# Gathering the second expert table 16 rows behind the first instead of 32, with activations and weights per head

**Profile.** One profiled execution on the slowest core, in us unless ns is written; L12 is line 12 of the kernel. 1 busy time (PEld: TensorE's weight loads), 2 busy tenths in 40 slices (PEclk: granted clock), 3 DMA queues, 4 the chain that ended last, 5 costly groups with the idle time before them and its releaser, 6 DMA issues.

```text
span 1659.2 us, 20640 instructions
## 1 busy us (share of the span) xinstructions
PE 1498.1 (90%) x8231; PEld 1054.1 (64%) x8231; DVE 1051.8 (63%) x1833; ACT 536.3 (32%) x757; POOL 522.2 (31%) x580
## 2 busy tenths in 40 slices
PE   5999999999999999999999998878777778987788
PEld 4977999879787999889777687322222223432234
DVE  3376655445485655453898689867676767675454
ACT  3445544344343544343413212221212121112111
POOL 3100000000000000000000045677777777777771
PEclk9999999999999999999999999999999999999999
DMA  9767656768665655564432679999999999999993
GB/s 360 268 235 287 253 182 206 260 204 316 254 220 184 244 178 194 188 220 144 144 124 79 235 287 417 419 419 419 419 420 419 419 420 419 419 419 419 419 419 161
DMA packets 116121, 485.76 MB, mean 293 GB/s; under 512 B 13520, under 2 KB 14224, under 8 KB 99648
## 3 DMA queue, kind: packets, MB, share of 16 engines
q0 software_dynamic: 78144, 281.10, 42.0%
q1 hardware_dynamic: 37888, 203.44, 33.8%
HBM read 483.39 MB, written 1.08 MB: 292 GB/s over the span
## 4 chain that ended last, share of the span: by engine, by line
PE 29%; POOL 13%; DMA 12%; DVE 9%; issue 5%; ACT 1%; POOLq 0%; DVEq 0%; ACTq 0%
PE G L1066 10%; PE G L1077 10%; POOL late L601 7%; DMA arena<-in_peer_u,mod 5%; POOL mod L601 3%; PE M L1699 2%; PE G L1550 2%; POOL arena L601 2%; POOL ybuf L601 2%; DMA arena<-in_peer_v,mod 2%; DMA mod<-in_peer_v,mod 2%; DMA late<-in_peer_u,mod 1%; DVE mod L2622 1%; DVE late L2622 1%; DMA late<-in_peer_v,mod 1%
## 5 line engine op out<-in xcount | busy, mean ns | idle before, releaser
L1805 DVE TENSOR_TENSOR wlo<-ring,whi 128x2048 fp32r<-128x2048 f32 x118 | 270.4, 2292 | 256.0 <-ACT whi L623 255.5
L623 ACT ACTIVATE whi<-ring 128x2048 fp32r<-128x2048 f32 x118 | 225.9, 1914 | 343.4 <-PE G L1077 187.7
L1699 PE MATMUL M<-late,cB 128*128 128x512 f32 x480 | 234.2, 614 | 50.2 <-DMA late<-in_peer_v,mod 50.1
L2622 DVE SCALAR_TENSOR_TENSOR late<-late,small,G 128x1024 f32<-128x1024 f32 x128 | 162.4, 1279 | 104.8 <-DMA late<-in_peer_u,mod 104.8
L1699 PEld LDWEIGHTS M<-late,cB 128*128 128x128 f32 x480 | 82.8, 189 | 199.6 <-DMA late<-in_peer_v,mod 134.9
L990 ACT ACTIVATE cB<-consts,mod 128x128 f32<-128x128 f32 x240 | 90.2, 398 | 361.1 <-PE M L1699 357.5
L1699 PE MATMUL M<-mod,cB 128*128 128x512 f32 x240 | 119.1, 622 | 30.3 <-DMA mod<-in_peer_v,mod 27.7
L601 POOL DMA_INDIRECT late<-in_peer_u,mod x128 | 121.8, 951 | 43.2 <-issue 34.8
L601 POOL DMA_INDIRECT late<-in_peer_v,mod x128 | 122.5, 957 | 39.1 <-issue 32.0
L555 POOL DMA_DIRECT2D gate_rows<-mod x8 | 4.6, 579 | 393.7 <-DVE mod L1903 393.7
L1699 PEld LDWEIGHTS M<-mod,cB 128*128 128x128 f32 x240 | 41.9, 192 | 104.8 <-DMA mod<-in_peer_v,mod 68.8
(11 more groups left out here) (448 smaller groups left out, 2464.3 us busy)
## 6 DMA issues: line engine op xcount, KB each, us to landing
ring<-in_wpack SPq DMA_DIRECT2D x180, 1024.0 KB, 5.3
mod<-in_wpack SPq DMA_DIRECT2D x8, 1024.0 KB, 8.6
late<-in_wpack SPq DMA_DIRECT2D x4, 1024.0 KB, 20.7
mod<-gate_rows POOLq DMA_DIRECT2D x8, 256.0 KB, 4.3
late<-in_peer_u,mod POOLq DMA_INDIRECT x128, 11.4
late<-in_peer_v,mod POOLq DMA_INDIRECT x128, 11.6
xs<-in_x SPq DMA_DIRECT2D x1, 1024.0 KB, 13.3
arena<-in_wsT POOLq DMA_DIRECT2D x1, 1024.0 KB, 11.1
```

The lines of the kernel that those rows point to most:

```text
L623: nc.scalar.activation(whi[:, q % 2, :], ring[:, SLOT[raw], :], ACT.Copy).then_inc(hi_done, 1)
L1699: ins = nc.tensor.matmul(M[:, nb, :], diags[:, k % DIAGS, :], rowbufs[g % GBUF][:, nb, :], start=(n == 0), stop=(n == NSEL - 1))
L1805: V.tensor_tensor(wlo[:, q % 2, :], ring[:, SLOT[raw], :], whi[:, q % 2, :].bitcast(F32), ALU.subtract).then_inc(raw_free[SLOT[raw]], 1)
L2622: V.scalar_tensor_tensor(out=row, in0=row, scalar=rstd[:, t:t + 1], in1=G[:, t, :, :], op0=ALU.mult, op1=ALU.mult, accum_out=dots[:, t, n: ...
```

**Timings so far.**

| what | before |
|---|---|
| time of the profiled execution | 1661.04 us |
| its span | 1659.2 us |
| median of three runs | 1657.4 us |
| TensorE busy | 1498.1 us, 90% of the span |
| VectorE busy | 1051.8 us, 63% |
| ScalarE busy | 536.3 us, 32% |
| GpSimd busy | 522.2 us, 31% |
| moved by DMA | 485.76 MB; in the queue of the gathers 281.10 MB |
| GB/s in the slices (41.5 us each) from the 25th to the last but one | 417 to 420 |
| GB/s in the last slice | 161 |
| line 1699, second table's rows on TensorE (`late` buffers) | 480 matmuls, 234.2 us busy |

**Computes.**

```python
sc = jnp.einsum('bshcd,hckd->bshck', q, sub_keys)
sv, si = lax.top_k(sc, PEER_TOPK)
...
top_s, top_j = lax.top_k(cand_s, PEER_TOPK)
eidx = jnp.take_along_axis(cand_i, top_j, axis=-1)
gate = jax.nn.softmax(top_s.astype(jnp.float32), axis=-1).astype(h.dtype)
...
def one_block(args):            # 128 tokens
    xt, et, gt = args
    u = expert_u[et]
    v = expert_v[et]
    act = jax.nn.gelu(jnp.einsum('tnd,td->tn', u, xt)) * gt
    return jnp.einsum('tn,tnd->td', act, v)
```

**Change tried.** The order of the gathers changes: row n of the second table now follows row n + 16 of the first, across steps and tiles, where it followed row n + 32. The activation and the weight are made for 16 rows (one head) at a time, twice in each step. On ScalarE the activation of the first head and the second exponential move around the copies of the scores. At the end 16 rows of the second table stand alone instead of 32, and VectorE takes every other one of those 16. Work between the two tiles is put at other rows.

```diff
@@ -39,6 +39,7 @@
 HALF = 2048
 GBUF = 16
 EARLY_ROWS = 6
+LAG = 16
 HEADS = 2
 SLICE = HEADS * PK
 SLICES = H // HEADS
@@ -171,15 +172,15 @@
     return f"raw_free{SLOT[h]}", USE[h] + 1
 
 
-GATHERS = [(kind, q // SLICES, q % SLICES * SLICE + n) for step in range(STEPS + 1) for n in range(SLICE)
-           for kind, q in ((0, step), (1, step - 1)) if 0 <= q < STEPS]
+GATHERS = [(kind, i // NSEL, i % NSEL) for step in range(TT * NSEL + LAG)
+           for kind, i in ((0, step), (1, step - LAG)) if 0 <= i < TT * NSEL]
 PLACE = {row: g for g, row in enumerate(GATHERS)}
 
 
 def by_pe(row):
 
     kind, t, n = row
-    return kind == 1 and not (t == TT - 1 and n >= NSEL - SLICE and n % 2 == 0)
+    return kind == 1 and not (t == TT - 1 and n >= NSEL - LAG and n % 2 == 0)
 
 
 READ = [sum(not by_pe(row) for row in GATHERS[:g + 1]) for g in range(len(GATHERS))]
@@ -971,16 +972,16 @@
                 v = topv[:, q % SLICES * HEADS:(q % SLICES + 1) * HEADS, :]
                 nc.scalar.activation(v, v, ACT.Exp).then_inc(sem("gate_exp"), 1)
 
-            def expert_gelu(q):
+            def expert_gelu(q, part):
                 t, s = divmod(q, SLICES)
-                act.wait_ge(sem("row_read"), READ[PLACE[0, t, (s + 1) * SLICE - 1]])
-                n = slice(s * SLICE, (s + 1) * SLICE)
+                n = slice(s * SLICE + part * LAG, s * SLICE + (part + 1) * LAG)
+                act.wait_ge(sem("row_read"), READ[PLACE[0, t, n.stop - 1]])
                 nc.scalar.activation(actv[:, t, n], dots[:, t, n], ACT.Gelu_apprx_tanh).then_inc(sem("gelu"), 1)
 
-            def spread(q, first=0, last=SLICE):
+            def spread(q, first, last):
 
                 t, s = divmod(q, SLICES)
-                act.wait_ge(sem("weighted"), q + 1)
+                act.wait_ge(sem("weighted"), 2 * q + first // LAG + 1)
                 for n in range(s * SLICE + first, s * SLICE + last):
                     if not by_pe((1, t, n)):
                         continue
@@ -1024,25 +1025,25 @@
                         expert_columns()
                 elif e == 3:
                     gate_exp(0)
-                elif e == 5:
-                    gate_exp(1)
                 elif e in (6, 7):
                     sub_scores(e - 4)
+            expert_gelu(0, 0)
+            gate_exp(1)
             for q in range(SLICES, STEPS):
-                if q == 6:
-                    expert_gelu(0)
                 sub_scores(q)
             for q in range(STEPS):
+                if q:
+                    expert_gelu(q, 0)
                 if 0 < q < STEPS - 1:
                     gate_exp(q + 1)
-                if q:
-                    expert_gelu(q)
                 if q == SLICES:
                     spread(q, 0, DIAGS)
                     embed_square(0)
-                    spread(q, DIAGS)
+                    spread(q, DIAGS, LAG)
                 else:
-                    spread(q)
+                    spread(q, 0, LAG)
+                expert_gelu(q, 1)
+                spread(q, LAG, SLICE)
                 if q == SLICES + 1:
                     embed_sigmoid(0)
             embed_square(TT - 1)
@@ -2625,7 +2626,7 @@
             def expert_sum(t, n):
 
                 row = row_in((1, t, n))
-                if n == NSEL - SLICE:
+                if n == NSEL - LAG:
                     ins = V.tensor_scalar(T[:, :, :], row, actv[:, t, n:n + 1], None, ALU.mult)
                 else:
                     dve.wait_ge(sem("row_read"), READ[PLACE[1, t, n - 2]])
@@ -2633,18 +2634,20 @@
                                                  op0=ALU.mult, op1=ALU.add)
                 ins.then_inc(sem("row_read"), 1)
 
-            def expert_weights(q):
+            def expert_weights(q, part):
 
                 t, s = divmod(q, SLICES)
                 h, n = slice(s * HEADS, (s + 1) * HEADS), slice(s * SLICE, (s + 1) * SLICE)
-                dve.wait_ge(sem("gate_exp"), q + 1)
-                link(V.tensor_reduce(gsum[:, h], topv[:, h, :], AX_X, ALU.add))
-                link(V.reciprocal(grec[:, h], gsum[:, h]))
-                link(V.tensor_tensor(gateT[:, t, n].rearrange("p (h k) -> p h k", h=HEADS), topv[:, h, :],
-                                     bcast(grec[:, h], 2, PK), ALU.mult))
-                dve.wait_ge(sem("gelu"), q + 1)
+                if part == 0:
+                    dve.wait_ge(sem("gate_exp"), q + 1)
+                    link(V.tensor_reduce(gsum[:, h], topv[:, h, :], AX_X, ALU.add))
+                    link(V.reciprocal(grec[:, h], gsum[:, h]))
+                    link(V.tensor_tensor(gateT[:, t, n].rearrange("p (h k) -> p h k", h=HEADS), topv[:, h, :],
+                                         bcast(grec[:, h], 2, PK), ALU.mult))
+                n = slice(s * SLICE + part * LAG, s * SLICE + (part + 1) * LAG)
+                dve.wait_ge(sem("gelu"), 2 * q + part + 1)
                 V.tensor_tensor(actv[:, t, n], actv[:, t, n], gateT[:, t, n], ALU.mult).then_inc(sem("weighted"), 1)
-                dve.wait_ge(sem("weighted"), q + 1)
+                dve.wait_ge(sem("weighted"), 2 * q + part + 1)
 
             def peer_done(t):
 
@@ -2704,20 +2707,22 @@
             first_heads()
             for q in range(STEPS):
                 t, s = divmod(q, SLICES)
-                if q == SLICES + 1:
-                    peer_done(0)
                 for n in range(SLICE):
                     if n in (0, 8, 16) and q + 1 < STEPS:
                         choose(q + 1, n // 8)
-                    if (q, n) == (5, 12):
+                    if n == LAG:
+                        expert_weights(q, 0)
+                    if (q, n) == (4, 18):
+                        peer_done(0)
+                    elif (q, n) == (4, 28):
                         embed_norm(0)
-                    elif (q, n) == (5, 20):
+                    elif (q, n) == (5, 4):
                         embed_turned(0)
-                    elif (q, n) == (7, 4):
+                    elif (q, n) == (6, 20):
                         embed_add(0)
                     expert_dot(t, s * SLICE + n)
-                expert_weights(q)
-            for n in range(NSEL - SLICE, NSEL, 2):
+                expert_weights(q, 1)
+            for n in range(NSEL - LAG, NSEL, 2):
                 expert_sum(TT - 1, n)
             peer_done(1)
             last_turned()
```

**After the run.** Run time went up by 1.0%.

The changed kernel takes 1675.8 us, the median of four runs (1671.63 to 1678.38); the kernel before 1657.47 us (median of four runs, 1655.56 to 1659.7). The ratio is 1.0102, with a 95% interval of 1.0082 to 1.0121: slower by 18 us.

A forecast was written before the change was run, and what follows sets the result against it. Transfers were taken to bound the kernel; DMA idling from about 1032 to 1042 us adds 10 us, never made up, with under 1 us change at the end: 1667 us, 8 times in 10 between 1661 and 1674.

The forecast's parts named there:

- What bounds the layer: Expert layer: transfers bound it at 417 to 420 GB/s, 1.25 us a row; idle microseconds add to the end.
- The main cause: Layer start: a gather needs the second table's first row summed, so DMA idles about 1032 to 1042 us, +10 us.
- The delay of that gather: Layer start: GpSimd stalls from 1020.7 to about 1040 us, some 19 us, before the 34th gather goes out.
- free the last scores of ScalarE's activation: TensorE before its first sum: last scores no longer wait for the activation and end at about 1036.5 us.
- the price of the first row: TensorE's sum of the second table's first row, after a copy and a diagonal, takes 1.95 us.
- What the rows in flight cover: During GpSimd's stall: transfers already issued run on until about 1032 us, so DMA idles only from then.
- the restart: After GpSimd's stall: 2 us until a restarted gather flows, bringing DMA idling to about 1042 us.
- the 33rd gather: Layer start: goes out as before, at 1019.43 us, with the stall beginning only after it, from 1020.7 us.
- The end: Layer end: 16 rows alone instead of 32 change under 1 us, as VectorE and TensorE keep ahead of 1.25 us a row.

**Why the prediction was right in direction and cause, and too small.**

**What bounds the layer: right.** The prediction said that the transfers of the expert rows bound the kernel, that the change moves the same bytes, and that idle time of the DMA engines is never made up. The profile after has 419 GB/s from 1060 to 1600 us, as before, and by 1060 us it had moved 7.32 MB less, which is 17.5 us at that rate; the span grew by 17.4 us.

**The main cause: right.** The loss is made at the start of the layer, where a gather waits for TensorE's first sum. With 16 buffers, a gather needs the buffer of the one 16 places ahead of it. With a lag of 16 rows the first row of the second table is the 18th gather instead of the 34th, so the 34th needs it summed, and TensorE sums it only behind the scores of the second tile. In the changed kernel that gather went out at 1044.63 us, held by TensorE's sum, where before it went out at 1020.67, held by nothing. Moving only the four score products of the second tile behind the first rows brought 1675.8 us down to 1664.2 us. Letting the first 32 rows go alone as before, with the lag of 16 from row 64 on and the activation of the first 16 rows made earlier, gave 1656.8 us, the time of the kernel before (ratio 0.9995, 0.998 to 1.0009); the earlier activation alone gave 1675.1 us. So the new order costs nothing once the layer runs; it costs at the start, through the wait for the first sum.

**The delay of that gather: mis-sized by 5 us.** The prediction let GpSimd stall from 1020.7 to about 1040 us, some 19 us. Measured from the layer's first gather, the 34th came 24.3 us later than before. Two steps failed.

The first is that the change would free the last scores of ScalarE's activation, so that they end at about 1036.5 us, 74.8 us behind the first gather. They ended at 1037.43 + 2.04 = 1039.5, 78.1 us behind it, and before it was 78.0: nothing was freed. The wait for 32 rows went, but the activation and the exponential of the first heads, with two table loads of 1.28 us, moved into the chain of scores on ScalarE, and TensorE waited 2.52 us there instead of 0.87. With those two made earlier, among the queries, the scores did end at 74.7 us. That is over 3 of the 5 us.

The second is the price of the first row, 1.95 us, a mean over the whole layer. In the changed kernel the 34th gather went out 4.0 us after the first sum began, at the lower granted clock that stood there before the change too (eight matmuls, which are two rows, took 5.45 us before and 5.44 after). With the scores moved behind the first rows the granted clock was 1.00 and the same step took 2.2 us.

**What the rows in flight cover: mis-sized by 3 us.** The prediction let transfers run on to 1032 us, 11.3 us into the stall, and took 2 us for the restart: 9.3 us covered, and 10 us lost. The changed kernel and three variants of it, with delays of 9.5 to 24.3 us, each lost the delay less 6.2 to 6.7 us. Taken at 419 GB/s, what moved after the time at which the 34th gather was due makes 10.5 us in the changed kernel, and by 1060 us 4.1 us of transfer were missing since that gather went out; with the first activation made earlier it is 10.5 and 4.1 us again. So most of the 3 us is the restart. The profile before shows the same: from the layer's first gather at 961.73 to 972.5 us some 4.2 us of transfer are missing in the same way.

The prediction also had the 33rd gather go out as before. It went out at 1032.12 us instead of 1019.43, because ScalarE's program put the first activation behind the queries and VectorE stood 12.78 us for it. This is not why the cover was short: with the activation made earlier that gather waited 6.38 us, near the 6.04 of before, and the cover was 6.2 us.

Together, 5 us more delay and 3 us less cover make the 10 us of the forecast into the 18 us measured.

**VectorE's wait: not the main cause.** It is a long wait that the change made, and the obvious suspect. With the activation made earlier the wait was gone, the median was 1675.1 us (1667.8 to 1677.9), and the layer itself was 3.1 us shorter in its profile. With the scores moved instead, the wait stayed at 12.81 us and 10 us came back in the profile. With both, another 4.2 us came back: behind TensorE's wait VectorE's is mostly hidden, and it shows once TensorE's is short.

A page of the Trainium skill bears on that wait: "TensorE: Matmul & The Clock Gate", in the section on the 16 sub-arrays, says that the queues of ScalarE and VectorE are strictly first in, first out. The trace agrees: the activation had its last number at 1011.5 us and ran at 1030.04, behind work that stood ahead of it.

**The end: right.** Sixteen rows alone at the end instead of 32 were to change under 1 us. From the last row that VectorE adds to the end of the span it is 22.6 us before (1636.61 to 1659.2) and 22.6 us after (1653.96 to 1676.6). The stronger sign is the run with the first 32 rows alone: it has the new end, and its last row came 0.1 us later than before, measured from the first gather.

**What to carry to other kernels.**

When buffers are reused in a fixed order, ask for each one which engine frees it, and what that engine's program has ahead of the freeing work: a shorter lag moves the first slow consumer earlier, and the whole stream stops behind it; here the gather that needed it came 24.3 us late. A stall of the issuing engine costs its length less what is in flight, and the restart costs again; so measure that cover (here 6.4 us, 10.5 in flight less 4.1 for the restart, with 16 buffers of 1.25 us each) rather than take the usual time from issue to landing for it. When a change moves small work to another place in an engine's program, look at what it stands ahead of now: here it moved into the chain that counted. And change an order in the middle of a stream without fear if the start can keep the old one: the run that kept the first 32 rows alone had the new lag for 208 of 256 rows at no cost (and no gain).

**What the runs showed of the hardware that was not expected.**

TensorE's clock fell just where it hurt. From the windows before and then after, 1030 to 1050 us (window, us; busy us of PE, PEld, DVE, ACT, POOL; clock granted to TensorE; DMA share; GB/s):

```profile
1030.00:1040.00 10.00, 4.67 (x28) 3.89 (x26) 9.86 (x34) 3.70 (x6) 6.86 (x8) 0.88 1.02 419
1040.00:1050.00 10.00, 9.12 (x17) 4.01 (x18) 9.96 (x28) 4.18 (x13) 4.68 (x5) 0.78 1.03 419
```

```profile
1030.00:1040.00 10.00, 5.22 (x25) 4.53 (x24) 9.61 (x16) 4.19 (x8) 0.94 (x1) 0.70 0.17 59
1040.00:1050.00 10.00, 9.37 (x18) 4.17 (x19) 1.47 (x4) 4.14 (x13) 4.15 (x5) 0.79 0.33 105
```

After the change TensorE was busy 5.22 of 10 us, waiting for ScalarE between the score products, and the granted clock was 0.70 in this window and 0.79 in the next, a mix of its two levels, 1.2 and 2.4 GHz. Before, it was 0.88 and 0.78: the dip was there already, but no gather waited for TensorE then. Eight matmuls of the sum took 5.44 us there, against 1.88 us for four at 1045.91. With the activation made earlier, all score products from 1030 us on took 1.13 us and the clock held 0.99 in the first window; it fell to 0.84 in the next, and the first eight matmuls of the sum took 5.37 us all the same.

A stopped stream of gathers does not restart at its full rate: after the stop it ran at 292, 326, 356 and 372 GB/s in four slices of 2.5 us, as it does at the very start of the layer (216, 305, 328 and 390). At 419 GB/s the four slices after the stop would have moved 4 x 419 - 1346 = 330 GB/s x 2.5 us more, which is 2 us of the loss. Counted from the issue of the gather, with the time until it flows, the restart cost 4.1 us.

The layer's first gather went out between 957.82 and 963.96 us in the six profiled executions, though the program up to there is the same in all; that spread of 6 us is as large as some of the differences between kernels here, and measuring from the first gather takes it out.
